# Conditioning products written to two column groups of the TensorE array

## What was changed

The eight chunks of a unit go alternately to two groups of array columns: even chunks add up at partitions 64k and 64k+1, odd chunks at 64k+32 and 64k+33. ScalarE copies 64 partitions instead of two. The turning matmul contracts over all 128 partitions with a 0/1 matrix `fold` that picks partitions 0, 32, 64, 96 for one vector and 1, 33, 65, 97 for the other, so that it also adds the two halves. For that the row buffer and the PSUM tile are cleared once in each of the two stages, and the products wait for it. TensorE increments a semaphore (`ada_settled`) after the wait in front of each product; nothing waits for that semaphore.

```diff
@@ setup, GpSimd
+                    link(pool.memset(K["fold"][:], 0.0))
+                    for j in range(4):
+                        link(pool.affine_select(out=K["fold"][:], in_=K["fold"][:], compare_op=ALU.not_equal, fill=1.0,
+                                                base=-32 * j, pattern=[[-1, 2]], channel_multiplier=1))
@@ class AdaUnits
+        self.settled = s["ada_settled"]
     def part(self, k):
-        return slice(64 * k, 64 * k + 2)
+        return slice(64 * k, 64 * k + 64)
     def product(self, pe, k, w, n):
         pe.wait_ge(self.out[k], n)
+        pe.sem_inc(self.settled, 1)
         for c in range(KD):
-            mm = pe.matmul(self.prod[self.part(k), 0:ADA_U], self.K["cond"][:, c, :], w(c), start=(c == 0), stop=(c == KD - 1))
+            j = 64 * k + 32 * (c % 2)
+            mm = pe.matmul(self.prod[j:j + 2, 0:ADA_U], self.K["cond"][:, c, :], w(c), start=(c < 2), stop=(c >= KD - 2))
         mm.then_inc(self.made[k], 1)
     def copy(self, act, k, n):
...
-        act.activation(self.rows[0:2, k, :], self.prod[self.part(k), 0:ADA_U], ACT.Copy).then_inc(self.out[k], 1)
+        act.activation(self.rows[self.part(k), k, :], self.prod[self.part(k), 0:ADA_U], ACT.Copy).then_inc(self.out[k], 1)
     def turn(self, pe, k, n, i):
...
-            mm = pe.matmul(self.cols[:, c:c + 2], self.rows[0:2, k, m * P:m * P + P], self.K["ident"][0:2, 0:2],
-                           start=True, stop=True)
+            mm = pe.matmul(self.cols[:, c:c + 2], self.rows[:, k, m * P:m * P + P], self.K["fold"][:], start=True, stop=True)
@@ both stages (the prep stage's buffer is called arows)
-        rows = sbuf(ctx, nc, "ada_rows", [2, 2, ADA_U])
+        rows = sbuf(ctx, nc, "ada_rows", [P, 2, ADA_U])
@@ both stages, TensorE, before the first unit or pass
+                    pe.wait_ge(s["ada_zeroed"], 2)
@@ both stages, VectorE, first
+                    dve.memset(rows[:], 0.0).then_inc(s["ada_zeroed"], 1)
+                    dve.memset(prod[:], 0.0).then_inc(s["ada_zeroed"], 1)
```

More of the change, by code:

```diff
@@ L300, in turn @@
             c = 2 * (i * (ADA_U // P) + m)
-            mm = pe.matmul(self.cols[:, c:c + 2], self.rows[0:2, k, m * P:m * P + P], self.K["ident"][0:2, 0:2],
-                           start=True, stop=True)
+            mm = pe.matmul(self.cols[:, c:c + 2], self.rows[:, k, m * P:m * P + P], self.K["fold"][:], start=True, stop=True)
         mm.then_inc(self.turned[k], 1)
-ADA_SEMS = ["made0", "made1", "rows0", "rows1", "turned0", "turned1"]
+ADA_SEMS = ["made0", "made1", "rows0", "rows1", "turned0", "turned1", "ada_zeroed", "ada_settled"]
 def adaln_finish(link, dve, K, tiles, gains):
@@ L1213, in rwkv_prep_phase @@
         aw = sbuf(ctx, nc, "ada_w", [P, 2, KD, ADA_U])
-        arows = sbuf(ctx, nc, "ada_rows", [2, 2, ADA_U])
+        arows = sbuf(ctx, nc, "ada_rows", [P, 2, ADA_U])
         prod = psum(ctx, nc, "ada_prod", [P, 512])
@@ L1359, in _ @@
                 def _(dve):
+                    dve.memset(arows[:], 0.0).then_inc(s["ada_zeroed"], 1)
+                    dve.memset(prod[:], 0.0).then_inc(s["ada_zeroed"], 1)
                     dve.memset(reset[:], 1.0).then_inc(s["ready"], 1)
@@ L3525, in trunk_kernel @@
             "order": keep("order", P, 2, 2, P),
+            "fold": keep("fold", P, 2),
             "PT": keep("PT", P, PT_COLS), "taps": keep("taps", P, AB_T, 3), "cond": keep("cond", P, KD, 2),
```

## The program it belongs to

```python
def adaln(cond, w, b):                       # cond: (1, 1024); w: (1024, 6 * 1024)
    m = jax.nn.silu(cond) @ w + b
    return jnp.split(m[:, None, :], N_MOD, axis=-1)

for layer in range(DEPTH):                   # DEPTH = 2
    sh1, sc1, g1, sh2, sc2, g2 = adaln(cond, P['ada_w'][layer], P['ada_b'][layer])
    h = rms_norm(x, P['norm1_g'][layer]) * (1.0 + sc1) + sh1
    ...                                      # mixer
    x = x + g1 * y
    h = rms_norm(x, P['norm2_g'][layer]) * (1.0 + sc2) + sh2
    x = x + g2 * conv_ffn(h, ...)
```

## The kernel as it stood

| What | Value |
|---|---|
| median of 3 runs | 4451.93 us (4445.13 to 4463.72) |
| profiled execution, its own time | 4458.97 us |
| span of its trace | 4457.3 us |
| TensorE busy | 3899.0 us (87%) |
| VectorE busy | 2200.9 us (49%) |
| ScalarE busy | 1041.9 us (23%) |
| GpSimd busy | 856.6 us (19%) |
| mean granted TensorE clock | 0.94 of full speed |
| passes of `ada_prod` from `ada_head_w` | 128, the first at 52.7 us |
| passes of `ada_prod` from `ada_w` | 640, from 532.8 to 790.7 us |
| their busy time in the prep stage | 161.2 us |
| loads of `ada_w` | 40 of 1024 KB, median 5.8 us from issue to landing |

### One profiled run, no edit

One profiled execution on the slowest core, in us unless ns is written; L12 is line 12 of the kernel. 1 busy time (PEld: TensorE's weight loads), 2 busy tenths in 40 slices (PEclk: granted clock), 3 DMA queues, 4 the chain that ended last, 5 costly groups with the idle time before them and its releaser, 6 DMA issues. The chain is left out here.

```text
span 4457.3 us, 85636 instructions
## 1 busy us (share of the span) xinstructions
PE 3899.0 (87%) x34561; PEld 3549.4 (80%) x34561; DVE 2200.9 (49%) x3884; ACT 1041.9 (23%) x1789; POOL 856.6 (19%) x700
## 2 busy tenths in 40 slices
PE   5999888377777688689999999799897799999998
PEld 3999633266666577489999999699875799999998
DVE  2433345433333355566564565622066765546555
ACT  3100234422222244523110110211154231001001
POOL 2222100000000333011212222122123112222221
PEclk8999889688888899899999999899998899999999
DMA  4222377412112222411111111122232211111111
GB/s 141 80 90 90 134 260 247 173 54 59 45 50 55 65 76 73 152 48 38 42 41 44 38 40 45 30 84 88 71 103 81 75 34 36 49 42 33 47 45 64
DMA packets 418941, 341.38 MB, mean 77 GB/s; under 512 B 62452, under 2 KB 398509, under 8 KB 416109
## 3 DMA queue, kind: packets, MB, share of 16 engines
q1 hardware_dynamic: 407137, 268.05, 20.0%
q0 software_dynamic: 10384, 60.98, 3.4%
q10 hardware_dynamic: 1152, 8.39, 0.5%
HBM read 260.87 MB, written 76.33 MB: 76 GB/s over the span
## 5 line engine op out<-in xcount | busy, mean ns | idle before, releaser
L99 PE MATMUL ffn_ps<-HU,split_w 128*128 128x384 f32 x4224 | 858.2, 334 | 3.9 <-DVE HL L1023 2.4
L99 PEld LDWEIGHTS ffn_ps<-HU,split_w 128*128 128x128 f32 x4224 | 743.3, 188 | 5.8 <-DVE HL L1023 3.7
L91 POOL TENSOR_TENSOR split_w<-ffn_w,split_w 128x1024 fp32r<-128x1024 f32 x178 | 427.5, 2401 | 1643.5 <-DVE split_w L86 1643.5
L99 PE MATMUL ffn_out_ps<-split_w 128*128 128x384 f32 x3168 | 557.3, 336 | 23.0 <-DVE split_w L91 14.5
L99 PEld LDWEIGHTS ffn_out_ps<-split_w 128*128 128x128 f32 x3168 | 553.6, 189 | 25.5 <-issue 15.1
L934 DVE SCALAR_TENSOR_TENSOR rstd<-u_tile,ffn_taps,rstd 128x945 f32<-128x945 f32 (+3 forms) x440 | 490.3, 1114 | 85.5 <-ACT rstd L881 71.4
L99 PE MATMUL ffn_ps<-HL,split_w 128*128 128x384 f32 x2112 | 489.5, 334 | 0.0
L99 PEld LDWEIGHTS ffn_ps<-HL,split_w 128*128 128x128 f32 x2112 | 377.1, 188 | 0.0
L99 PE MATMUL in_ps<-HU,in_w_upper 128*128 128x384 f32 (+1 forms) x1344 | 308.2, 337 | 28.7 <-DVE in_w_lower L91 26.6
L968 DVE SCALAR_TENSOR_TENSOR XT<-ffn_out_ps,tile_gate,XT 128x384 f32 (+3 forms) x320 | 157.9, 515 | 329.8 <-PE ffn_out_ps L99 328.4
L99 PE MATMUL in_ps<-HU,in_w_lower 128*128 128x384 f32 (+1 forms) x1344 | 307.8, 336 | 0.0
(11 more groups left out here) (462 smaller groups left out, 5407.5 us busy)
## 6 DMA issues: line engine op xcount, KB each, us to landing
ffn_w<-in_ffn_w_in_dram SPq DMA_DIRECT2D x88, 512.0 KB
ada_w<-in_ada_w_dram SPq DMA_DIRECT2D x40, 1024.0 KB, 5.8
rwkv_units<-unit_rows POOLq DMA_DIRECT2D x8, 2304.0 KB, 9.4
un<-rwkv_units SPq DMA_DIRECT2D x36, 512.0 KB, 3.4
z_even<-z_tile POOLq DMA_DIRECT2D x31, 576.0 KB, 3.1
in_w<-in_ab_w_in_dram SPq DMA_DIRECT2D x31, 512.0 KB
gun<-gdn_units SPq DMA_DIRECT2D x72, 192.0 KB, 3.6
z_odd<-z_tile POOLq DMA_DIRECT2D x24, 576.0 KB, 4.9
```

Of the source, the lines that this page charges most:

```text
L91: return eng.tensor_tensor(out.bitcast(F32R), x, up, ALU.subtract)
L99: mm = pe.matmul(o, w(a).bitcast(F32R), r.bitcast(F32R), start=(first and n == 0), stop=(last and n == 2))
```

## Expected

TensorE was taken to bound the head stage; products, then weight transfers, the prep stage. Gains of 12 us (head) and 32 us (prep), together 44 us off 4451.93 us, gave 4408 us, range 4388 to 4438 us.

## On the chip

Faster: a run takes 1.1% less time than it did.

The changed kernel takes 4406.14 us (median of 4 runs, 4396.23 to 4418.39) against 4449.22 us before (4 runs), a ratio of 0.9893 with a 95% interval of 0.9872 to 0.9914. The prediction was 4408 us, in a range of 4388 to 4438 us. The profiled execution took 4408.10 us; its span is 4406.4 us.

What follows compares the result with a forecast made beforehand.

Steps and rivals of the forecast that it cites:

- The 1.58 us: Head and prep stages: time each unit was to save once its chunks alternate between two column groups.
- 63 us for the prep stage: Prep stage: 40 units at 1.58 us each, a saving the prediction said the stage can't keep.
- The hint from the first two units: Head stage, before: 32 passes of two units in different groups took 8.10 us, hinting that groups overlap.
- Predicted 12 us: Head stage: net gain from seven units at 1.58 us, a first at about 2.5 us, less clears.
- VectorE's wait: Head stage: VectorE idle for 18.69 us until it copies the last columns; TensorE sets the pace.
- the two clears: Head stage: products now wait for them, at an estimated cost of about 1 us.
- 4.1 us: Head stage, first two units: the first, cold one saves about 2.5 us, the other 1.58 us.
- 32 us in the sum: Prep stage: predicted gain of four passes at 8 us each.
- each of four passes 8 us: Prep stage: each pass was to fall from 66.00 to 58 us; VectorE's two waits bound it at about 20 us.
- transfers would take over from the products: Prep stage: weight transfers limit the gain, with 49 us of transfers remaining in a 66.00 us pass.
- both predicted gains: Head stage 12 us and prep stage 32 us, together 44 us.
- the prep term: Prep stage: the 32 us gain, four passes at 8 us each.

## Afterwards

### Why the prediction was right, and where its parts were off

**The main cause.** The conditioning products' passes run side by side when they go to different column groups. That is 30 to 35 us of the gain of 43.1 us: with everything of the change kept but the second group the kernel took 4441.28 us, 13.1 us less than the kernel before, and with it 4406.14 us. A unit's 16 passes take 3.62 us in one group and 1.90 us in two. They take 3.62 us too when neighbours write to different places of the same group, and 2.76 us when all even chunks come before the odd ones. For two groups the ratio is 3.62 / 1.90 = 1.9. Nor do next neighbours alone overlap: the unit with all even chunks first gained four slots by its one switch of groups (3.62 - 2.76 = 0.86 us at 0.215 us a slot).

**The size of a product.** The 1.58 us that the prediction takes off a unit, in the head stage and in its 63 us for the prep stage, was the author's estimate for nine slots of 16, 2.04 us; no run shows it. Measured are 1.90 us, 1.72 us less than before, as for eight slots: the 16 passes start in eight pairs, 6 to 7 ns apart in the unit at 66.20 us. The error is 0.14 us a unit and cost the sum little. The hint from the first two units was sound: in the trace before, four passes of the second start 4 to 6 ns behind the last four of the first, between 57.14 and 57.80 us.

**The head stage, right.** Predicted 12 us (its terms add up to 12.6 us), measured 11.9 us (its end moved from 95.44 to 83.52 us). TensorE bound that stage, as the prediction read from VectorE's wait, and the two clears held up the first product by 1 us (53.70 instead of 52.66 us). Some later units followed each other only every 2.9 us instead of 2.4 us, since ScalarE's squares stood between the copies, and the first two units, for part of which 0.50 of the clock was granted (up to 56.52 us before, from 54.00 to 57.41 us in the change), saved 3.7 us (4.43 instead of 8.10 us) where the prediction had 4.1 us. Over half of that came back because the passes of the other units fell by 1.72 us each, not 1.58 us.

**The prep stage, right in kind, 32 us in the sum and 22.5 us in the changed kernel's trace.** The prediction gave each of four passes 8 us because transfers would take over from the products. They did: with half the weights loaded, prep fell from 248.4 to 221.5 us. What it mis-sized is the fourth pass. The first three took 61.1, 62.2 and 59.7 us, where they had taken 73.3, 67.3 and 66.6 us, 24 us of gain as predicted; the fourth took 65.4 us, 1.6 us more than before. There the last weight load was issued at 742.23 us, just behind a 2.3 MB store at 741.90 us, and landed after 10.5 us; the last unit waited 5.91 us for it and VectorE 17.49 us for the matmul behind that unit. In the change without TensorE's semaphore increments, and with them moved ahead of the head stage, the last load was issued over 2 us ahead of the store and landed after 5.0 and 5.2 us, and that pass took 59.7 and 57.4 us. With all even chunks first it was issued 0.3 us ahead of a store in two passes of four and landed after 11.6 us; these passes took 76.1 and 72.3 us, the other two 61 us, and prep as a whole gained nothing (270.5 us). No run moved the store alone; the cause is read from these traces. In the three kernels with alternating groups and all weights prep took 248.4, 236.5 and 240.3 us, one execution each, so 22 to 34 us of gain; 32 us was within reach, but not in this trace. Nor had the prediction counted a lower clock: in the second pass TensorE was busy 51.14 of 62.20 us instead of 60.16 of 66.00 us, and its granted clock was 0.75 instead of 0.90, with some units at 3.58 us instead of 1.90 us.

**A term that the sum lacked.** About 13 us came from a stage that the change doesn't touch: that is how much faster the kernel with all of the change but the second group is than the kernel before (4441.28 against 4454.39 us). In the trace they lie in the RWKV scan, 546 us instead of 564 us at nearly the same granted clock (0.90 and 0.89), and there in TensorE's idle time (117.1 instead of 139.4 us). The change puts eight more instructions ahead of the scan in TensorE's program, as counted in the programs: seven by the semaphore increments of the head stage, one by the wait for the clears. The traces of the eight kernels at that distance have 3636 to 3647 us after prep, those at nought and one have 3661.6 and 3655.7 us, and the eight kernels stall at the same instructions of the scan, the other two elsewhere. With the increments alone, also eight instructions, the kernel before gained 7 us (ratio 0.9987, 0.9976 to 0.9997). The stalls of 2.6 to 3.7 us where the scan's loop turns back stand in every trace; those that move with the distance lie inside the loop's straight code. Why the scan stalls at these places stays open.

**What stays open.** Without increments the change is as fast as with them (4406.04 us), although half of the scan's part is lost (556.5 us, between the 564 us before and 538 to 549 us with eight instructions): its prep stage was 11.9 us shorter, 5.7 us of that in the fourth pass, where the last load met no store. Whether the increment ahead of each product costs the prep stage the rest, or transfers fell better in that execution, was not settled; with the increments moved out of the products the kernel took 4401.83 us, 4 us less than the change, which is within the spread of the runs.

So the kind and the place of both predicted gains were right, and the total came so close by luck: the prep term was about 9 us too large for this trace, and a term of about 13 us was missing.

### What to carry to other kernels

Where products are as narrow as these, neighbours in the order of issue can be sent to different column groups: here matmuls on a stationary 128x2 operand then ran side by side, 16 passes in 1.90 us instead of 3.62 us, and the sum over the groups cost next to nothing, because a matmul already turned the result (0.61 us for its four passes, 0.60 us before). A faster consumer moves the loads too: the last load of the fourth prep pass was issued 0.85 us ahead of the store before and 0.33 us behind it in the change, and landed after 5.9 and 10.5 us. Read from the timeline which load falls beside which store, because here one such load went with a pass that lost all it had gained. And a kernel with a long loop on TensorE should be compared with a control that has the same number of instructions ahead of the loop, or luck of that size, some 13 us here, goes to the change.

### What the runs showed of the hardware

- One switch from one column group to another let four passes of the second run beside the first's last four (2.76 us instead of 3.62 us for 16 passes); alternating at every chunk overlapped all of them (1.90 us).
- Alternating the place in PSUM within one column group overlapped nothing (3.62 us).
- With shorter products TensorE was busy 51.14 of 62.20 us in the second prep pass instead of 60.16 of 66.00 us, and its granted clock there was 0.75 instead of 0.90; a unit in two groups took 3.58 us at a granted 0.50 (at 551.89 us) and 1.90 us at 1.00 (at 560.60 us), one in one group 3.62 us at 1.00 (at 61.23 us).
- In the four kernels with two groups and all weights in the prep stage, the last 1 MB load of a prep pass landed after 10.5 to 11.6 us when it was issued within 0.35 us of a 2.3 MB store (three times), and after 4.5 to 5.2 us when it was issued 2 us or more ahead.
- Eight more instructions ahead of the scan, whose code is unchanged, went with 15 to 26 us less in the scan, out of 564 us (eight executions), and its stalls moved to other passes.
